# A sum of experts leaves PSUM through ScalarE, and norms stand closer in the timetable

**Profiler page.** The page is one execution under the profiler, slowest core; times in us unless marked ns, Lnnn a source line. Parts: engine busy times, 40 slices in busy tenths (PEclk is TensorE's granted clock), DMA queues, the critical chain, the costliest instruction groups (busy, mean ns, idle before and its releaser), DMA issues.

```text
span 2739.7 us, 24107 instructions
## 1 busy us (share of the span) xinstructions
PE 2194.1 (80%) x7331; PEld 1137.6 (42%) x7331; DVE 1556.0 (57%) x3943; ACT 655.4 (24%) x1655; POOL 1724.1 (63%) x1585
## 2 busy tenths in 40 slices
PE   5875999977778887688886799998778877677776
PEld 3653655543433442243442365555343433222222
DVE  0026556675566777544555665667566688544444
ACT  1222225322112112122321222532212112111111
POOL 3005565656566766777777566666657777777775
PEclk9768999999999999999999899999999999999999
DMA  9847998989899999999999799899989999999997
GB/s 313 261 153 262 375 391 301 337 299 386 291 394 395 393 378 397 350 399 401 375 384 377 292 389 388 306 323 327 334 299 355 351 364 342 366 352 405 407 407 308
DMA packets 359635, 954.02 MB, mean 348 GB/s; under 512 B 29248, under 2 KB 159572, under 8 KB 359380
## 3 DMA queue, kind: packets, MB, share of 16 engines
q0 software_dynamic: 222976, 810.02, 78.5%
q1 hardware_dynamic: 99348, 98.60, 10.8%
q10 hardware_dynamic: 37184, 43.86, 4.8%
HBM read 950.00 MB, written 2.36 MB: 348 GB/s over the span
## 4 chain that ended last, share of the span: by engine, by line
PE 38%; DMA 22%; POOL 19%; DVE 11%; issue 8%; ACT 2%; ACTq 0%; SPq 0%; DVEq 0%; POOLq 0%
PE ps L1361 19%; DMA v_rows<-in_peer_v_dram,idx 11%; DMA u_rows<-in_peer_u_dram,idx 10%; POOL v_rows L467 10%; POOL u_rows L460 9%; PE ps L1131 5%; DVE u_rows L1027 5%; PE ps L1180 3%; PE ps L1312 2%; PE ps L1175 1%; PE ps L1110 1%; PE ps L1258 1%; PE ps L1284 1%; DMA ring<-in_w_ada_dram 1%; DMA ring<-in_w_in_dram 1%
## 5 line engine op out<-in xcount | busy, mean ns | idle before, releaser
L1361 PE MATMUL ps<-v_rows,diag 128*128 128x512 f32 x3072 | 1521.9, 629 | 425.6 <-DMA v_rows<-in_peer_v_dram,idx 237.6
L1027 DVE CUSTOM_DVE_ANT_0 u_rows<-u_rows,h 128x1024 f32<-128x1024 f32 x768 | 940.8, 1227 | 929.1 <-DMA u_rows<-in_peer_u_dram,idx 922.1
L460 POOL DMA_INDIRECT u_rows<-in_peer_u_dram,idx x768 | 879.5, 1145 | 449.7 <-issue 228.5
L467 POOL DMA_INDIRECT v_rows<-in_peer_v_dram,idx x768 | 821.1, 1069 | 519.5 <-PE ps L1361 353.2
L1361 PEld LDWEIGHTS ps<-v_rows,diag 128*128 128x128 f32 x3072 | 566.7, 198 | 1210.0 <-issue 929.8
L749 ACT ACTIVATE diag<-ident,weight 128x128 f32<-128x128 f32 x768 | 245.3, 390 | 534.3 <-DVE weight L1035 532.1
L743 ACT ACTIVATE gelu<-dots 128x4 f32<-128x4 f32 x192 | 39.4, 205 | 927.7 <-DVE dots L1027 924.9
L1131 PE MATMUL ps<-hT,q_tile 128*128 128x128 f32 (+1 forms) x1024 | 181.0, 330 | 0.0
L1131 PEld LDWEIGHTS ps<-hT,q_tile 128*128 128x128 f32 x1024 | 161.2, 194 | 35.9 <-issue 23.3
L1180 PE MATMUL ps<-ring,hT 128*128 128x256 f32 x480 | 116.6, 399 | 7.5 <-DMA ring<-in_w_in_dram 4.3
L1180 PEld LDWEIGHTS ps<-ring,hT 128*128 128x128 f32 x480 | 96.5, 202 | 35.8 <-issue 17.2
(11 more groups left out here) (176 smaller groups left out, 1394.3 us busy)
## 6 DMA issues: line engine op xcount, KB each, us to landing
ring<-in_w_ada_dram SPq DMA_DIRECT2D x48, 1024.0 KB, 14.8
q_tile<-in_peer_wq_dram ACTq DMA_DIRECT2D x32, 1024.0 KB, 13.1
ring<-in_w_in_dram SPq DMA_DIRECT2D x28, 1024.0 KB, 14.8
ring<-in_w_out_dram SPq DMA_DIRECT2D x16, 1024.0 KB, 12.7
u_rows<-in_peer_u_dram,idx POOLq DMA_INDIRECT x768, 6.7
v_rows<-in_peer_v_dram,idx POOLq DMA_INDIRECT x768, 6.6
ln_g<-in_ln_g_dram ACTq DMA_DIRECT2D x6, 512.0 KB, 8.1
ln_b<-in_ln_b_dram ACTq DMA_DIRECT2D x6, 512.0 KB, 10.7
```

Source lines behind the costliest of these rows:

```text
L460: nc.gpsimd.indirect_dma_start(u_rows[:, n % SLOTS, :], None, table_u, bass.IndirectOffsetOnAxis(idx[:, turn % NB, k:k + 1], 0)).then_inc( ...
L467: nc.gpsimd.indirect_dma_start(v_rows[:, n % SLOTS, :], None, table_v, bass.IndirectOffsetOnAxis(idx[:, turn % NB, k:k + 1], 0)).then_inc( ...
L1027: V.tensor_tensor_reduce(out=u_rows[:, n % SLOTS, :], in0=u_rows[:, n % SLOTS, :], in1=h2[:, turn % NB, :], scale=1.0, scalar=0.0, op0=ALU ...
L1361: ins_ = M.matmul(ps_y[:, half * 512:(half + 1) * 512], diag[:, n % DIAGS, :], v_rows[:, n % SLOTS, half * 512:(half + 1) * 512], start=(n ...
```

**Timings so far.**

- time, median of 3 runs: 2731.96 us (2723.61 to 2733.38)
- profiled execution: time, span: 2741.54 us, 2739.7 us
- TensorE, busy: 2194.1 us (80%)
- VectorE, busy: 1556.0 us (57%)
- ScalarE, busy: 655.4 us (24%)
- GpSimd, busy: 1724.1 us (63%)
- moved by DMA: 954.02 MB, mean 348 GB/s
- DMA engines, busy in each fortieth of the span: 0.8 to 0.9 or more in nearly all, 0.9 or more in most
- chain that ended last: PE 38%, DMA 22%, POOL 19%, DVE 11%, issue 8%, ACT 2%
- granted TensorE clock, mean: 0.945

**Reference program.**

```python
def one_chunk(args):
    xc, ic, gc = args
    a = jnp.einsum('td,tkd->tk', xc, u[ic])
    return jnp.einsum('tk,tkd->td', gc * jax.nn.gelu(a, approximate=False), v[ic])
...
ff = peer(h2, lw["peer_wq"], lw["peer_k1"], lw["peer_k2"], lw["peer_u"], lw["peer_v"])
x = post_norm(ALPHA * x + g2 * ff, lw["ln2_g"], lw["ln2_b"])
```

**Modification.** In the first five turns ScalarE copies the finished sum from PSUM to the SBUF tile `product` and gives PSUM free; VectorE multiplies that copy by the gate, in place, two slots later, and adds it to x. The sixth turn keeps VectorE's read from PSUM. The parts of `update` behind the read stand two slots later, and so do the root, the loads of the norm's tables and the stores that hang on them.

In the mixers the norms of a stage's blocks stand 2 slots apart and not 3 before the projection, and 3 and not 4 after the output projection; `START` of the last stage is two slots later. So in all stages but the last the projection starts 1 (one block) or 2 (two blocks) slots earlier; in the last it starts in the same slot. The query of a stage with two blocks comes one more slot earlier.

```diff
-START = [-1000, BASE[0], BASE[1] + 134, BASE[2] + 3]
+START = [-1000, BASE[0], BASE[1] + 134, BASE[2] + 5]
...
-        self.proj = self.norm + 3 * self.nb + 2
+        self.proj = self.norm + 2 * self.nb + 2
...
-        self.query = self.post + 4 * (self.nb - 1) + 6
+        self.query = self.post + 3 * (self.nb - 1) + 6
...
+            def sums():
+
+                for turn in range(TURNS - 1):
+                    yield (turn + 1) * PICKS
+                    act.wait_ge(v_free, (turn + 1) * PICKS)
+                    st.step(nc.scalar.copy(product, ps_y), y_free)
+                    act.sem_inc(y_copied, 1)
...
-                yield at_
-                dve.wait_ge(v_free, at_)
-                st.step(V.tensor_tensor(product, ps_y, gate[:, stream(b), :], ALU.mult), y_free)
-                yield at_ + 1
+                yield at_ + 2
+                if turn + 1 < TURNS:
+                    dve.wait_ge(y_copied, turn + 1)
+                    step(V.tensor_tensor(product, product, gate[:, stream(b), :], ALU.mult))
+                else:
+                    dve.wait_ge(v_free, at_)
+                    step(V.tensor_tensor(product, ps_y, gate[:, stream(b), :], ALU.mult))
+                yield at_ + 3
                 step(V.scalar_tensor_tensor(x[:, b, :], x[:, b, :], ALPHA, product, ALU.mult, ALU.add))
...
-                yield at_ + 2
+                yield at_ + 4
                 spread(b, stats_y[:], mv_y[:], rstd_y[:], var_y_ready)
-                yield at_ + 3
+                yield at_ + 5
...
-                yield at_ + 4
+                yield at_ + 6
                 st.step(V.tensor_tensor(x[:, b, :], x[:, b, :], ln_b[:], ALU.add), x_ready)
```

More of the change, by code:

```diff
@@ L116 @@
 LN_LOADS = [(-1000, 0, 1, [0, 1]),
-            (PLANS[1].post + 7, 0, 2, [("y", 0), ("y", 1)]),
-            (2 * PICKS + 5, 1, 1, [2]),
+            (PLANS[1].post + 6, 0, 2, [("y", 0), ("y", 1)]),
+            (2 * PICKS + 7, 1, 1, [2]),
             (PLANS[2].post + 3, 0, 2, [("y", 2)]),
-            (3 * PICKS + 5, 1, 1, [3]),
-            (PLANS[3].post + 7, 1, 2, [("y", 3), ("y", 4), ("y", 5)])]
+            (3 * PICKS + 7, 1, 1, [3]),
+            (PLANS[3].post + 6, 1, 2, [("y", 3), ("y", 4), ("y", 5)])]
 LN_LAST = [e[3][-1] for e in LN_LOADS[:-1]]
@@ L366, in program @@
         y_free = sem("y_free")
+        y_copied = sem("y_copied")
         x_ready = sem("x_ready")
@@ L528, in roots @@
                 for i, b in enumerate(T_.bs):
-                    yield T_.norm + 3 * i
+                    yield T_.norm + 2 * i
                     root(rstd[:, b:b + 1])
@@ L534, in roots @@
                     for k in (0, 2):
-                        yield T_.post + 4 * i + k
+                        yield T_.post + 3 * i + k
                         root(rstd[:, b:b + 1])
@@ L539, in roots_y @@
                 for turn in range(TURNS):
-                    yield (turn + 1) * PICKS + 2
+                    yield (turn + 1) * PICKS + 4
                     st.take(var_y_ready)
@@ L579, in mixer @@
                 for i, b in enumerate(bs):
-                    yield T_.norm + 3 * i + 3
+                    yield T_.norm + 2 * i + 3
                     if i == 0:
@@ L693, in mixer @@
                 for i, b in enumerate(bs):
-                    yield T_.post + 4 * i + 5
+                    yield T_.post + 3 * i + 5
                     act.wait_ge(ada_ready, len(PARTS) * l + 3)
                     modulate(b, SH2, SC2)
-                    yield T_.post + 4 * i + 7
+                    yield T_.post + 3 * i + 7
                     st.take(turn_ready)
@@ L730, in norms @@
                     load_ln(l, which)
+            def sums():
[4 more added lines that the diff above has]
+                    act.sem_inc(y_copied, 1)
             def results():
                 for turn in range(TURNS - NB, TURNS):
-                    yield (turn + 1) * PICKS + 6
+                    yield (turn + 1) * PICKS + 8
                     b = turn % NB
@@ L752, in _ @@
             beside = Beside(modulation(0), modulation(1), *[mixer(s) for s in range(4)], *[late(s) for s in range(4)],
-                            *[roots(s) for s in range(4)], roots_y(), second(1), second(3), norms(), results())
+                            *[roots(s) for s in range(4)], roots_y(), second(1), second(3), norms(), sums(), results())
             beside.until(-1 - WEIGHT_AHEAD)
@@ L867, in mixer @@
                     spread(b, stats[:, b], mv[:, b], rstd[:, b:b + 1], var_ready)
-                    yield T_.norm + 3 * i + 1
+                    yield T_.norm + 2 * i + 1
                     st.step(normalize(xhat[:, b, :], b, mv[:, b], rstd[:, b:b + 1], std_ready), xhat_ready)
@@ L945, in mixer @@
                     m_, r_ = mv[:, b], rstd[:, b:b + 1]
-                    yield T_.post + 4 * i
+                    yield T_.post + 3 * i
                     spread(b, stats[:, b], m_, r_, var_ready)
-                    yield T_.post + 4 * i + 1
+                    yield T_.post + 3 * i + 1
                     if i == 0:
@@ L952, in mixer @@
                     step(V.tensor_tensor(x[:, b, :], x[:, b, :], ln_g[:], ALU.mult))
-                    yield T_.post + 4 * i + 2
+                    yield T_.post + 3 * i + 2
                     ins_ = V.tensor_tensor(x[:, b, :], x[:, b, :], ln_b[:], ALU.add)
@@ L958, in mixer @@
                     spread(b, stats[:, b], m_, r_, var_ready)
-                    yield T_.post + 4 * i + 3
+                    yield T_.post + 3 * i + 3
                     st.step(normalize(xhat[:, b, :], b, m_, r_, std_ready), xhat_ready)
@@ L1154, in mixer @@
                 for i, b in enumerate(bs):
-                    yield T_.norm + 3 * i + 2
+                    yield T_.norm + 2 * i + 2
                     if i == 0:
@@ L1316, in mixer @@
                 for i, b in enumerate(bs):
-                    yield T_.post + 4 * i + 4
+                    yield T_.post + 3 * i + 4
                     if i == 0:
@@ L1324, in mixer @@
                     transposes(b)
-                    yield T_.post + 4 * i + 6
+                    yield T_.post + 3 * i + 6
                     st.take(hT_ready)
```

**After the run.** The changed kernel took 2695.19 us at the median of 4 executions, the kernel before 2727.78 us beside it (4 executions). The class that was held likeliest, faster by over 0.5% with a chance of 0.66, came. One of the four executions ran at a mean granted clock of 0.655 and took 3144.05 us; the ratio leaves it out.

The account below looks back on a forecast made before the run. Away from the projections the gathers were taken to bound the kernel. Five turns giving back about 4 us of DMA time each, 20 us, with the closer norms counted as nothing, led to 2712 us, range 2699 to 2725 us.

Parts of the forecast that it names:

- The wait at the handover: Where one turn gives way to the next: ScalarE's copy lets TensorE go on at about 689.1 us, 3.6 us sooner.
- What it returns: At five handovers GpSimd's next gather moves up 4 to 5 us; each gives back about 4 us of DMA time: 20 us.
- The copy's price: ScalarE pays 1.01 us a copy, 5 us extra in idle time; VectorE still pays one 1.2 us multiply off the path.
- The clock: At TensorE's restart after a handover: with a shorter stop the granted clock, before 0.67 over 7 us, should hold.
- The closer norms: In the mixers: they move stages by one to three slots without removing work; counted as nothing, within 5 us either way.
- The feared way to 2740 us: TensorE's projection work meets new gathers, or the later update delays the last stage, while gathers win nothing: about 2740 us.

**Why the prediction was right in its mechanism and short in its size.**

**The wait at the handover: right, and the main cause.** The forecast was that VectorE reads a finished sum late, because a dot product that waits for its gather stands before the read in program order, and that ScalarE can free the PSUM 3.6 us sooner. The waits of TensorE for that PSUM fell from 36.2 to 14.0 us over five handovers, 4.4 us at each. They are the main cause of the gain: with the copy alone and the old norms, TensorE came from its first add to its restart at the fifth handover in 2153.2 us where the kernel before took 2172.5 us, 19.3 us less for 21.4 us of waiting less. With no copy and the read two slots later the waits grew by 23.9 us, that stretch by 17.2 us, and the kernel took 2747.96 us against 2725.19 us. So a microsecond of this wait costs 0.7 to 0.95 us of the kernel.

**What it returns: right.** The forecast took 4 us of gathering for each handover, 20 us in all. Behind the first restart the DMA share in 7 us is 0.97 where it was 0.33, which is 4.5 us. The stretch from first add to fifth restart, which leaves the start-up out, is 24.7 and 19.1 us shorter in two profiles of the changed kernel. The ratio of the whole change in 10 further executions, 0.992 [0.9889, 0.9951] or 21.8 us, fits too, but it is no clean proof of the 20: these executions had a mean granted clock of 0.956 against 0.948 for the kernel before beside them, so some of it is most likely the start-up.

**The copy's price: right for the copy.** The copy takes ScalarE 0.99 us (1.01 forecast), and VectorE's multiply 1.22 us from either memory. "Without removing work" did not say that the closer norms add some: ScalarE loads its function tables seven times more, 9.0 us, which no measured time shows as a loss.

**The clock: wrong, without weight.** A shorter stop was to hold the clock. After a stop of 2.7 us it still showed 0.76 in the next 7 us (0.67 after 6.6 us), and the first two picks took 3.12 us, not 3.78.

**The closer norms: within their bounds.** "I count them as nothing, within 5 us either way": alone they gave a ratio of 0.9985 [0.9957, 1.0013], about 4 us and not clear of zero. The feared way to 2740 us, a timetable that costs more than the gathers win, did not show.

**The step that failed: a term that the sum did not have, the start-up.** The sum held only the handovers and the norms, and its range of 2699 to 2725 us took the time to TensorE's first add for a constant; 2695.19 us lies below it. It isn't constant, and no weight was given to stage 0, whose projection the closer norms start one slot earlier.

The first add came at 223.6 us in the profile before and at 201.7 us in the one after, 21.9 of the 48.6 us between the two, since TensorE ran 40 us of stage 0 at the lower of its clock levels in one and at the upper in the other. The new order of stage 0's tiles does not decide the start-up: profiles with the old order had the first add at 204.6 us as well as at 223.2, with the new order at 222.9 us as well as at 204.1. The start-up alone, cut off after 8 picks, took 234.2 to 246.5 us in the old order and 230.6 to 249.1 us in the new. But the short form is more frequent where the order is new: a mean granted clock of 0.954 or more, the sign of it, is on record in 18 of 33 executions with the new order, 9 of 13 with the whole change, and in 16 of 83 with the old one. The three executions behind the first ratio, 2687.65, 2692.87 and 2697.51 us, lie at the low end of ten later ones of the same kernel, 2689.45 to 2716.89.

So of the 32.6 us at the first medians some 20 are the handovers, up to 5 the norms, and the rest is most likely the short start-up. That is argued from these counts; which start-up each of the first executions had was only seen in the profiled one.

**What stays open.** What makes a start-up short is not known. The counts point to the new order of stage 0, but the whole kernel with that order alone had a ratio of 1.0001 [0.9973, 1.003] although 6 of its 10 executions had the high clock, and half of the high clocks with the new order are of the whole change, where the copy stands beside it. The copy alone gained 9.8 us by its ratio, with an interval of 0.8 to 19 us, although its profile has 19.3 us less in the long stretch; only 1 of its 10 executions had the high clock. That the copy and the norms together give more than the 13.9 us that they add up to alone, by way of the start-up, is not excluded: the change without its part in stage 0 had 0.9963 [0.9929, 0.9997], the whole change 0.992 and 0.988.

**What to carry to other kernels.**

Where an accumulator is handed over, ask which engine comes first to it in its own program order, not which one needs the data: a 1 us copy on an engine that has nothing queued freed PSUM 4 us sooner than a 1.2 us read behind an unrelated wait, and each microsecond of that wait was 0.7 to 0.95 us of the kernel, because full buffers stopped the gathers. Before an effect near 1% is forecast or believed, compare executions of one kernel, and read the change from a stretch that leaves out what varies: here first add to fifth restart told 19 us where ten whole executions of the copy alone told 10 with an interval from 1 to 19. Then take a second profile of the same kernel: that stretch moved by 5.6 us. And compare the granted clocks of whole executions, which tell which form each had.

**What the runs showed of the hardware that was not expected.**

The granted clock of TensorE can differ for the same work in the same place: with the old order of stage 0 it was 0.52 from 120 to 140 us in the kernel before and 0.91 in the one with all but stage 0 changed, with TensorE busy all 20 us in both. It ran on at 0.50 in the kernel before although by the profile, which models where a matmul ends, TensorE was never idle from 120 to 160 us (its attention of stage 0, between modulation tiles, took from 118.2 to 161.6 us, in the changed kernel's profile at the upper level from 113.4 to 140.4 us). The Trainium skill ("TensorE: Matmul & The Clock Gate", section "What's actually happening") says that the number of matmuls at the lower level at a kernel's start varies from run to run. What varied here is another stretch: the difference was about 20 us, and it arose between 60 and 160 us into the kernel, not at its first matmuls. The row of the kernel before, from 140 us on:

```profile
140.00:160.00 20.00, 20.00 (x113) 11.34 (x113) 1.85 (x8) 5.59 (x21) 0.00 (x0) 0.50 0.49 160
```

The gathers also ran at two paces: with identical instructions the last turn moved 370 to 384 GB/s from 2400 to 2520 us in one execution and 401 to 409 GB/s in another. The two last turns differ by 10.6 us; that the pace is all of it is not shown.
